# SwiGLU columns turned by VectorE in 32x32 squares and moved by ScalarE, in place of TensorE transposes

**Profile.** One profiled execution on the slowest core, in us unless ns is written; L12 is line 12 of the kernel. 1 busy time (PEld: TensorE's weight loads), 2 busy tenths in 40 slices (PEclk: granted clock), 3 DMA queues, 4 the chain that ended last, 5 costly groups with the idle time before them and its releaser, 6 DMA issues.

```text
span 1884.6 us, 21327 instructions
## 1 busy us (share of the span) xinstructions
PE 1857.4 (99%) x8392; PEld 1539.4 (82%) x8392; DVE 1307.1 (69%) x1363; ACT 862.7 (46%) x987; POOL 0.2 (0%) x4
## 2 busy tenths in 40 slices
PE   6999999999999999999999999999999999999998
PEld 5888888888888888888888888888888888888886
DVE  7998888888887887776655777666655454444464
ACT  6555543334444444645544446444443334444443
POOL 0000000000000000000000000000000000000000
PEclk9999999999999999999999999999999999999999
DMA  9998889999888898686454575777765555556553
GB/s 382 416 414 329 337 331 373 371 353 353 339 344 336 341 339 289 261 322 222 134 186 151 200 246 211 268 278 278 258 212 190 191 190 192 190 189 212 190 195 138
DMA packets 117891, 506.62 MB, mean 269 GB/s; under 512 B 13728, under 2 KB 13984, under 8 KB 98464
## 3 DMA queue, kind: packets, MB, share of 16 engines
q1 hardware_dynamic: 117792, 505.27, 73.1%
HBM read 503.10 MB, written 2.12 MB: 268 GB/s over the span
## 4 chain that ended last, share of the span: by engine, by line
PE 97%; DVE 1%; DMA 1%; ACT 1%; SPq 0%; issue 0%; DVEq 0%; ACTq 0%
PE banks L1144 31%; PE banks L1146 31%; PE banks L1145 31%; PE banks L1177 1%; DMA ada_early<-w_ada_tiles 1%; PE banks L1198 0%; PE banks L1211 0%; ACT scratch L757 0%; DVE w_lo L876 0%; PE banks L1222 0%; PE banks L1250 0%; PE banks L1239 0%; PE banks L1230 0%; DVE scratch L888 0%; ACT scratch L710 0%
## 5 line engine op out<-in xcount | busy, mean ns | idle before, releaser
L876 DVE TENSOR_TENSOR w_lo<-w_raw,w_hi 128x1024 fp32r<-128x1024 f32 x652 | 794.6, 1223 | 486.0 <-ACT w_hi L659 485.2
L659 ACT CAST w_hi<-w_raw 128x1024 fp32r<-128x1024 f32 x652 | 686.5, 1054 | 958.4 <-PE banks L1146 900.7
L1144 PE MATMUL banks<-w_hi,x_split 128*128 128x512 f32 x1776 | 700.0, 394 | 3.2 <-DVE x_split L995 2.5
L1146 PE MATMUL banks<-w_hi,x_split 128*128 128x512 f32 x1776 | 692.8, 390 | 0.0
L1145 PE MATMUL banks<-w_lo,x_split 128*128 128x512 f32 x1776 | 691.9, 390 | 0.0
L1144 PEld LDWEIGHTS banks<-w_hi,x_split 128*128 128x128 f32 x1776 | 333.9, 188 | 71.8 <-issue 3.8
L1146 PEld LDWEIGHTS banks<-w_hi,x_split 128*128 128x128 f32 x1776 | 333.8, 188 | 70.4
L1145 PEld LDWEIGHTS banks<-w_lo,x_split 128*128 128x128 f32 x1776 | 334.0, 188 | 67.3
L1144 PE MATMUL banks<-w_hi,hidden 128*128 128x512 f32 x704 | 274.4, 390 | 0.0
L1146 PE MATMUL banks<-w_hi,hidden 128*128 128x512 f32 x704 | 274.0, 389 | 0.0
L1145 PE MATMUL banks<-w_lo,hidden 128*128 128x512 f32 x704 | 273.9, 389 | 0.0
(11 more groups left out here) (135 smaller groups left out, 635.1 us busy)
## 6 DMA issues: line engine op xcount, KB each, us to landing
w_raw<-w_chunks SPq DMA_DIRECT2D x656, 512.0 KB, 4.2
ada_raw<-w_ada_tiles SPq DMA_DIRECT2D x102, 1024.0 KB, 6.2
ada_early<-w_ada_tiles SPq DMA_DIRECT2D x32, 1024.0 KB, 9.3
ada_raw_low<-w_ada_tiles SPq DMA_DIRECT2D x10, 1024.0 KB, 6.2
gate_row<-gate_rows SPq DMA_DIRECT2D x3, 1024.0 KB, 5.3
residual<-x_t SPq DMA_DIRECT2D x2, 1024.0 KB, 8.2
out_t<-residual SPq DMA_DIRECT2D x4, 512.0 KB, 3.1
table<-tables SPq DMA_DIRECT2D x1, 1664.0 KB, 9.5
```

The source lines that it names most:

```text
L659: nc.scalar.copy(w_parts(c)[0], raw[:, c % RING, :]).then_inc(hi_ready, 1)
L876: nc.vector.tensor_tensor(lo, raw[:, c % RING, :], hi.bitcast(F32), ALU.subtract).then_inc(lo_ready, 1)
L1144: nc.tensor.matmul(o, x_hi, hi, start=(first and k == k0), stop=False, skip_group_check=True)
L1146: ins = nc.tensor.matmul(o, x_lo, hi, start=False, stop=(last and k == k0 + KC - 1), skip_group_check=True)
```

**Old kernel.**

| what | value |
|---|---|
| time, median of 3 runs | 1887.47 us (1886.23 to 1887.59) |
| profiled execution, its time | 1886.38 us |
| profiled execution, its span | 1884.6 us |
| busy TensorE (PE) | 1857.4 us, 99% of the span |
| busy VectorE (DVE) | 1307.1 us, 69% |
| busy ScalarE (ACT) | 862.7 us, 46% |
| chain that ended last | PE 97%, DVE 1%, DMA 1%, ACT 1% |
| granted TensorE clock, mean | 0.998 |
| DMA | 506.62 MB, mean 269 GB/s |

**Task.**

```python
def _swiglu(h, w_gate, w_up, w_down):
    return (jax.nn.silu(h @ w_gate) * (h @ w_up)) @ w_down

def reference(x, c, w_ada, b_ada, g_ffn1, w1_gate, w1_up, w1_down, g_mix, w_in, w_out,
              g_ffn2, w2_gate, w2_up, w2_down, g_final):
    ada = (jax.nn.silu(c) @ w_ada + b_ada).reshape(b, 9, 1, 2048)
    sh1, sc1, gt1, sh2, sc2, gt2, sh3, sc3, gt3 = [ada[:, i] for i in range(9)]
    h = _modulate(_rmsnorm(x, g_ffn1), sh1, sc1)
    x = x + 0.5 * gt1 * _swiglu(h, w1_gate, w1_up, w1_down)
    h = _modulate(_rmsnorm(x, g_mix), sh2, sc2)
    x = x + gt2 * _token_mix(h, w_in, w_out)
    h = _modulate(_rmsnorm(x, g_ffn2), sh3, sc3)
    x = x + 0.5 * gt3 * _swiglu(h, w2_gate, w2_up, w2_down)
    return _rmsnorm(x, g_final)
```

**Modification.** The eight TensorE transposes of a body are gone. VectorE turns the product in 32x32 squares straight into the place of the body's rounded part (`hidden_plain`, `hidden` as float32); there a square is turned in itself but still lies on the partitions of its tokens. Sixteen ScalarE copies of 32 partitions x 256, four in each of the next four chunks, bring the squares to their partitions in `scratch3`. One ScalarE copy then rounds `scratch3` into `hidden`, and VectorE takes the remainder from `scratch3` rather than from PSUM. A body is turned no earlier than its last up chunk, the end of the opening, and six chunks behind the body before. The order of columns on the partitions is another one, so `hidden` has another shape, and the rows of the down weights are laid out to match on the host.

```diff
...
 ADA_PACE = ((OPEN_W + 2, 0), (MARKS["in"] - 8, 82), (MARKS["in"] + 6, 82), (MARKS["in"] + 33, 91),
             (MARKS["out"], 91), (MARKS["out"] + 20, 96), (MARKS["ffn2"] + 10, 96), (MARKS["ffn2"] + 78, 112))
 
+TURN_AT = []
+for g in GROUPS:
+    if g.kind == UP:
+        TURN_AT.append(max(g.last, OPEN_END, *[c + 6 for c in TURN_AT[-1:]]))
+
 
 def ada_chunks():
 
...
             put(e, ("silu", g.n))
         elif g.kind == UP:
             put(e, ("product", g.n))
-            turn = e + 2 if g not in WHOLE else OPEN_END + 2 * g.n
-            put(turn, ("turn_hid", g.n))
-            put(turn + 1, ("hid_lo", g.n))
+            put(TURN_AT[g.n], ("turn_hid", g.n))
+            for r in range(4):
+                put(TURN_AT[g.n] + 1 + r, ("move_hid", (g.n, r)))
+            put(TURN_AT[g.n] + 4, ("hid_hi", g.n))
+            put(TURN_AT[g.n] + 5, ("hid_lo", g.n))
         elif g.kind == IN:
             put(e, ("in_keep", g.n))
         else:
...
         araw = nc.alloc_sbuf_tensor_at("ada_raw", [P, LATE, D], F32, offset=late_at)
         whx = nc.alloc_sbuf_tensor_at("w_hi_ahead", [P, 2, CH], F32R, offset=late_at)
         wlx = nc.alloc_sbuf_tensor_at("w_lo_ahead", [P, 2, CH], F32R, offset=late_at + 2 * CH * 4)
-        hid = nc.alloc_sbuf_tensor_at("hidden", [P, FA * NT, 2 * T], F32R, offset=low)
+        hid = nc.alloc_sbuf_tensor_at("hidden", [P, FA, 2, NT * T], F32R, offset=low)
+        hid_plain = nc.alloc_sbuf_tensor_at("hidden_plain", [P, FA, 2, NT * T], F32, offset=low)
         proj = nc.alloc_sbuf_tensor_at("projections", [P, MIX_IN // P, T], F32, offset=low)
         proj_r = nc.alloc_sbuf_tensor_at("projections_split", [P, MIX_IN // P, T], F32R, offset=low)
         ada_early = nc.alloc_sbuf_tensor_at("ada_early", [P, EARLY, D], F32, offset=low)
...
 
         block = ctx.enter_context(nc.Block())
 
-        def hid_tiles(b):
+        def hid_at(b):
 
             n = b % BODIES
-            first = NT * (n if n < FA else n - FA)
-            return slice(first, first + NT)
+            return n if n < FA else n - FA
+
+        def hid_parts(b):
+            return [hid[:, hid_at(b), i, :].rearrange("p (m q i) -> p m q i", q=4, i=32) for i in range(2)]
+
+        def moved():
+
+            return s3[:, :].rearrange("p (q m i) -> p m q i", q=4, i=32)
 
         def hid_buf(b):
             return (s1, s2)[b % 2]
...
                     act.wait_ge(hid_turned, b - 1)
                 nc.scalar.activation(both(hid_buf(b)[:, :]), ps[:, 2 * g.side:2 * g.side + 2, :], ACT.Silu).then_inc(silu_ready, 1)
 
+            def move_hid(b, r):
+
+                if r == 0:
+                    act.wait_ge(hid_turned, b + 1)
+                    if b > 0:
+                        act.wait_ge(hid_ready, b)
+                for q in range(4):
+                    ins = nc.scalar.copy(s3[32 * r:32 * r + 32, q * T:q * T + T],
+                                         hid_plain[32 * q:32 * q + 32, hid_at(b), 0, r * T:r * T + T])
+                if r == 3:
+                    ins.then_inc(hid_moved, 1)
+
             def hid_high(b):
-                act.wait_ge(hid_turned, b + 1)
-                if b == 0:
-                    act.wait_ge(ada_step, ADA_EARLY)
-                elif b == 4:
-                    act.wait_ge(ada_step, ADA_EARLY + ADA_LOW)
-                nc.scalar.copy(hid[:, hid_tiles(b), 0:T], by_tile(4, NT)).then_inc(hid_hi, 1)
+                act.wait_ge(hid_moved, b + 1)
+                nc.scalar.copy(hid_parts(b)[0], moved()).then_inc(hid_hi, 1)
 
             def in_keep(i):
                 g = IN_GROUPS[i]
...
                 dve.wait_ge(silu_ready, b + 1)
                 nc.vector.tensor_tensor(both(gate), both(gate), ps[:, 2 * g.side:2 * g.side + 2, :], ALU.mult).then_inc(hid_f32, 1)
 
+            def turn_hid(b):
+
+                dve.wait_ge(hid_f32, b + 1)
+                nc.vector.transpose(hid_plain[:, hid_at(b), 0, :].rearrange("p (r t m) -> p r t m", r=4, t=2),
+                                    hid_buf(b)[:, :].rearrange("p (t r m) -> p r t m", t=2, r=4)).then_inc(hid_turned, 1)
+
             def hid_low(b):
                 dve.wait_ge(hid_hi, b + 1)
-                tiles = hid_tiles(b)
-                nc.vector.tensor_tensor(hid[:, tiles, T:2 * T], by_tile(4, NT), hid[:, tiles, 0:T].bitcast(F32),
-                                        ALU.subtract).then_inc(hid_ready, 1)
+                hi, lo = hid_parts(b)
+                nc.vector.tensor_tensor(lo, moved(), hi.bitcast(F32), ALU.subtract).then_inc(hid_ready, 1)
 
             def residual(r):
                 g = RES_GROUPS[r]
...
             def halves(x):
                 return lambda k, t: (x[:, k, t * P:t * P + P], x[:, k, T + t * P:T + t * P + P])
 
+            def hidden(k, t):
+
+                at = (t * NT + k % NT) * P
+                return hid[:, k // NT, 0, at:at + P], hid[:, k // NT, 1, at:at + P]
+
             def mixed(k, t):
                 hi, lo = y_split(k)
                 return hi[:, t * P:t * P + P], lo[:, t * P:t * P + P]
...
                     pe.wait_ge(in_kept, g.n + 1)
                 else:
                     pe.wait_ge(res_free, RES_GROUPS.index(g) + 1)
-
-            def turn_hid(b):
-                pe.wait_ge(hid_f32, b + 1)
-                if b == 0:
-                    pe.wait_ge(silu_ready, 2)
-                else:
-                    pe.wait_ge(hid_ready, b)
-                h, turned = hid_buf(b), by_tile(4, NT)
-                for n in range(NT):
-                    for t in range(2):
-                        ins = nc.tensor.transpose(turned[:, n, t * P:t * P + P], h[:, t * GW + n * P:t * GW + n * P + P], ident)
-                ins.then_inc(hid_turned, 1)
 
             def turn_x(j):
                 pe.wait_ge(xn_ready, j // 2 + 1)
...
                                                   proj[:, RG + 2 * p + i, t * P:t * P + P], ident)
                 ins.then_inc(y_turned, 1)
 
-            stage = {"turn_hid": turn_hid, "turn_qk": turn_qk, "scores": scores, "turn_p": turn_p,
+            stage = {"turn_qk": turn_qk, "scores": scores, "turn_p": turn_p,
                      "attend": attend, "ret_scores": ret_scores, "ret_out": ret_out, "turn_y": turn_y}
 
             def operand(g, i):
...
 
 def weights_in_order(w1_gate, w1_up, w1_down, w_in, w_out, w2_gate, w2_up, w2_down):
     flat = np.empty((CHUNKS, P, CH), np.float32)
-    ffn = [[chunks(w) for w in ws] for ws in ((w1_gate, w1_up, w1_down), (w2_gate, w2_up, w2_down))]
+    ffn = [[chunks(w) for w in ws] for ws in ((w1_gate, w1_up, turned_rows(w1_down)), (w2_gate, w2_up, turned_rows(w2_down)))]
     mix_in, mix_out = chunks(w_in), chunks(w_out)
     downs = 0
     for g in GROUPS:
...
             part = mix_in[g.n] if g.kind == IN else mix_out[g.column]
         flat[g.chunks] = part
     return flat
+
+
+def turned_rows(w):
+
+    return w.reshape(BODIES, 4, NT, 32, D).transpose(0, 2, 1, 3, 4).reshape(FF, D)
 
 
 def ada_in_order(w):
```

More of the change, by code:

```diff
@@ L420, in build @@
         hid_f32 = sem("hid_f32")
+        hid_moved = sem("hid_moved")
         hid_turned = sem("hid_turned")
@@ L810, in ret_hi @@
                 nc.scalar.copy(y_pair(p)[0], by_tile(y_bank(p), 2)).then_inc(y_hi, 1)
-            stage = {"silu": silu, "restore": restore, "turn_hid": hid_high, "in_keep": in_keep, "squares": squares, "root": take_root,
+            stage = {"silu": silu, "restore": restore, "move_hid": lambda m: move_hid(*m), "hid_hi": hid_high, "in_keep": in_keep, "squares": squares, "root": take_root,
                      "tail_squares": tail_squares, "warm_root": warm_root, "final": final, "mod": modulate, "turn_qk": keep_qk, "exp": exp, "turn_p": keep_p, "split_att": att_hi,
@@ L1102, in ret_lo @@
                 nc.vector.tensor_tensor(lo, by_tile(y_bank(p), 2), hi.bitcast(F32), ALU.subtract).then_inc(y_ready, 1)
-            stage = {"ada": ada_tile, "gate_col": set_gate, "mod_scale": mod_scale, "product": product, "hid_lo": hid_low,
+            stage = {"ada": ada_tile, "gate_col": set_gate, "mod_scale": mod_scale, "product": product, "turn_hid": turn_hid, "hid_lo": hid_low,
                      "residual": residual, "tail_residual": tail_residual, "partial": partial, "inverse": inverse,
@@ L1290, in operand @@
                         pe.wait_ge(hid_ready, done + i // 2 + 1)
-                    return halves(hid)
+                    return hidden
                 elif g.kind == OUT:
@@ L1324, in tail @@
                                 turn_unit(n, u)
-                        ins = product_chunk(g.first + i, halves(hid) if g.kind == DOWN else mixed, KC * i, 2 * g.side, False,
+                        ins = product_chunk(g.first + i, hidden if g.kind == DOWN else mixed, KC * i, 2 * g.side, False,
                                             i == g.count - 1, (t,))
```

**Predicted.** TensorE was taken to bound the kernel where the change acts, with the new work hidden in ScalarE's and VectorE's slack. The time before less the gain plus stalls, 1887.5 - 19.4 + 0.4, gave 1868.5 us, range 1865.5 to 1874.

**Effect.** The edit saved 0.81% of the run time.

| | before | after |
|---|---|---|
| time, median | 1886.89 us (1885.72 to 1887.59, 6 runs) | 1871.44 us (1870.62 to 1872.18, 6 runs) |
| span of the profiled execution | 1884.6 us | 1869.4 us |
| busy TensorE | 1857.4 us | 1839.1 us |
| busy VectorE | 1307.1 us | 1332.9 us |
| busy ScalarE | 862.7 us | 1002.7 us |

The ratio is 0.9919, with a 95% interval of 0.991 to 0.9929: 15.5 us faster.

What follows compares the result with a forecast made beforehand.

Steps and rivals of the forecast that it cites:

- The gain of a body: On TensorE, behind a body's eight transposes: the next matmul comes 0.88 us late, 22 x 0.88 = 19.4 us gained.
- The price of the new work: Per body: VectorE's turn 1.2 us or twice that; ScalarE's four copies beside a cast 3.4 us a chunk; both hidden.
- the stalls behind the opening: Behind the opening, where short bodies crowd together: 0.4 us left for stalls.
- the slack: Ahead of TensorE three chunks, about 8 us, lie ready; ScalarE's lag of some 4 us should be hidden.
- The prediction's count: Whole kernel: 1887.5 - 19.4 + 0.4 = 1868.5 us; chance of faster 0.93.
- The way to the other side: Copies and squares outrun the three chunks, TensorE waiting over 0.9 us every body; 1901 us at 1.5 each; slower 0.04.

**Why the prediction was right, and where it was short.**

The main cause is TensorE's time in the transposes. TensorE was busy for 99% of the span, and ScalarE's casts waited 900.7 us for it, so what it no longer does comes off the end. A body is 512 columns of the SwiGLU's inner width, turned by eight transposes before; the 22 bodies gain 0.91 us each, 20.1 us. With eight idle transposes a body put back, whose results nothing reads, the kernel took 1888.2 us against 1886.41 us for the kernel before in the same comparison: the gain was gone, though VectorE's turns and ScalarE's copies stayed.

- **The gain of a body.** The prediction read it from the timeline, 0.88 us by which the next matmul came late, and not from the 22.8 us of the transposes' busy time, which overlaps their neighbours. Measured 0.91 us. The difference of 0.03 us lies behind the transposes: the matmuls there start 0.229 us apart on average for nine matmuls, 0.227 us elsewhere. That slow stretch is there too behind the idle transposes, which nobody reads, so it isn't the reading of their banks.
- **The price of the new work.** VectorE's turn was taken as 1.2 to 2.4 us and measured 1.24 us. A ScalarE copy was bounded by a 595 ns activation and measured 404 ns. A cast and four copies make 2.74 us a chunk, where TensorE takes 2.72 us: for four chunks ScalarE is full and makes up no delay that it brings along. Such a delay came at body 1, whose copies kept ScalarE idle for 2.37 us until VectorE had turned it. The Trainium skill, page "VectorE: DVE Perf Modes", section "The three transpose paths", says that VectorE transposes 32x32 blocks only and leaves a grid of separate squares. The trace agrees: the turn itself is one pass of 1.24 us, and the sixteen copies that put the squares in place take 6.5 us of ScalarE.
- **The step that failed: the stalls behind the opening, sized at 0.4 us, were 4.5 us.** The prediction measured the slack by the weights alone, which lie three chunks, about 8 us, ahead of TensorE. ScalarE carries another thing that TensorE needs: the restore, a copy that brings partial sums, set aside in the opening (the first chunks, where six bodies are begun), back into TensorE's banks. In the kernel before, the fourth of these was done 0.5 us before TensorE's matmul needed it. After the change it stood in ScalarE's order behind two bodies' copies, and behind the 2.37 us for which ScalarE waited for VectorE's turn, and came at 213.28 instead of 212.50, though TensorE was there 2.6 us earlier, at 211.41 (0.23 us behind its last matmul) instead of 214.00. TensorE was idle for 2.8 us, which by the start times cost 2.9 us. It then ran 3.4 us at 0.51 of the clock, 1.2 of 2.4 GHz, which cost 1.6 us more. How much of the wait is the copies' own time and how much the late turn, no run separates.
- **That this is the whole loss** was shown by moving copies. With the copies of bodies 1 to 3 six chunks later the kernel took 1867.6 us and waited 1.4 us. With body 0's copies behind that restore as well, the wait was gone and the kernel took 1866.78 us; all 22 times 0.91 us were then there. The prediction's count, the time before less the gain and plus the stalls, is 1887.5 - 19.4 + 0.4 = 1868.5 us; the one by the traces is 1886.9 - 20.1 + 4.5 = 1871.3 us, against 1871.44 us measured. The range of 1865.5 to 1874 us covers the miss, but no term of the prediction names this restore.
- **The way to the other side**, copies that outrun the three chunks in every body, at 1901 us, did not come: TensorE has one new wait, in one place.

The half clock follows from the idling. With TensorE doing 21 idle transposes in that wait the granted clock stayed at 1.00 and the kernel took 1870.1 us, 1.3 us less although the weight matmuls on either side of the wait stood as far apart as without the filling (3.17 and 3.16 us). Waits of 1.4 and 1.6 us at the same place in two other runs were followed by no fall. The Trainium skill, page "TensorE: Matmul & The Clock Gate", section "Part 1: The HAM clock gate", says that activity is what releases the throttle; the traces agree in both directions, 0.51 behind the idle wait and 1.00 behind the filled one.

The Trainium skill, page "VectorE: DVE Perf Modes", section "Rules for kernel authors", advises TensorE for a 128x128 transpose where PSUM will do as its destination. Here TensorE was the engine that set the end, and taking 176 such transposes off it was worth 20.1 us of its time, so in this case the measurement speaks against that advice.

**What to carry to other kernels.**

Where one engine is busy for 99% of the span, work that moves to engines with idle time comes off the end, at the amount by which the timeline shows the next instruction late (0.88 read, 0.91 measured) and not at its busy time. Before work is added to an engine that runs its stages in order, list everything behind it that the bounding engine waits for, and read the slack of each: here the weights had 8 us and a restore 0.5 us. Read too what the moved work itself waits for: here a late turn on VectorE held ScalarE for 2.37 us. A wait of the bounding engine can cost more than its length: behind 2.8 us of idling the half clock cost another 1.6 us.

**What was not expected of the hardware.**

A ScalarE copy's time goes by its columns and not by its partitions: from PSUM, in the kernel before, a copy of 64x256 took 365 ns and a cast of 128x256 364 ns. From SBUF a copy of 32x256 took 404 ns; casts of 128x512 (620 ns) and 128x1024 (1054 ns) give an estimate of 403 ns for 128x256. So a body's sixteen copies of 32 partitions take 6.5 us for data that one 128x1024 cast handles in 1.05 us. Matmuls behind eight transposes start 0.229 us apart on average instead of 0.227 for nine matmuls, even where nothing reads the transposes' banks. It isn't the transposes either: with the copies of three bodies later, where TensorE waited 1.4 us and had no transposes near, ten matmuls behind the wait start 0.233 us apart on average (212.35, 212.59, 212.82, 213.06, 213.29 are the first). So the slow stretch follows either kind of interruption; no run here shows why.
